# Five slices of the conditioning matrices: summed on GpSimd instead of multiplied as strips on TensorE

## The chip, the cores and the metric

One NeuronCore of a Trainium2 chip runs the whole program. The time is the device time of one execution in microseconds; lower is better. The kernel before took 1922.81 us (median of three runs, 1921.26 to 1925.93).

## The reference

Two transformer-like blocks run over 256 tokens of width 1024, in fp32. What the change touches is the conditioning: a vector per block is passed through silu and multiplied with a wide matrix, and the result is cut into shifts, scales and gates.

```
mod_l = jnp.split((jax.nn.silu(c) @ ada_w[l] + ada_b[l])[:, None, :], 6, axis=-1)          # first block, 1024 x 6144
mod = jnp.einsum('bd,dn->bn', c_act, w_ada[layer]) + b_ada[layer]                          # second block, two layers
z = modulate(rmsnorm(x, norm1_w[l]), mod_l[0], mod_l[1]) @ w_in[l] + b_in[l]               # the big input projection
```

Behind the input projection of the first block stand three branches (a long convolution, a Fourier mixing and a two-directional recurrent attention), a merge, and a mixture of experts; the second block has attention of three kinds, a dense feed-forward layer and a second mixture of experts.

## The kernel before

**Units.** Weights stream from device memory through a ring in SBUF that, in this part, is four slots of 4608 columns. A unit is one slot's worth: 512 columns of a matrix, all 1024 rows, laid out as eight row blocks side by side (4096 columns), and 512 spare columns behind them. The conditioning matrices of the first block (`ada0`) and of the second block's first layer (`ada1`) are 24 units, numbered 0 to 23 in `ADA_UNITS`. Units 0 to 3 are done first, since the input projection needs them. Units 4 to 23 are spread over the ten passes of the input projection (`PASSES`), two to a pass: pass p holds units 4 + 2p and 5 + 2p.

**A pass.** `in_pass` (L1003) writes TensorE's order: a piece of the projection, the first unit's strip product, a piece, the first unit's column products, a piece, the second unit's strip product, the last piece, the second unit's column products. Between them stands other work of the branches (`between`), in passes 1 to 3 the norm and the spectra of the filters, in pass 5 the gates of the recurrent attention, in passes 6 to 9 its heads. TensorE executes strictly in this order, and so does each other engine in its own.

**Two ways to do a unit.** `strip_rows` (L744) multiplies the unit on TensorE with the vector as weights: eight products of 128 rows by 512 columns into one PSUM bank that collects all units, and the unit is released at once. Units in `SUMMED` are done by DVE instead: `ada_sum` (L2171) scales each of the eight row blocks by its part of the vector and adds them up into the spare columns of the slot; `strip_columns` (L761) then lets TensorE sum over the partitions with 16 small products, which wait for DVE, and only then is the unit released. For units that are not summed `strip_columns` does nothing (but for units 0 to 3 and the last).

**Loads.** SP issues the loads in the order `LOADS`, three transfers to a unit, and ahead of each waits until the unit that held its slot is released. `unit_order` writes the order of releases, which must be TensorE's, and `unit_plan` assigns slots: the slot whose last unit is released first. Where the second unit of a pass is summed, its release stands behind that of the pass's own unit.

**GpSimd.** Its queue (L619) holds DMA issues and waits for them: one at the start, ten that wait for the first half of pass 1 (`half_mm` 2, L622) and bring rows of biases, gates and routers, then two groups that wait for the long convolution and the normalization behind it, and the index work of the experts. It computes nothing but four memsets of one element.

Of the kernel before, what the change touches and what calls it, by code (L numbers as in the profile page):

```python
# [9 lines left out]
ALU = mybir.AluOpType  # L10
# [4 lines left out]
P = 128  # L15
# [3 lines left out]
KD = D // P  # L19
# [173 lines left out]
ROWS = ("v", "vc", "o")  # L193
ADA_UNITS = [("ada0", u) for u in range(NA)] + [("ada1", u) for u in range(NA)]
SUMMED = (10, 11, 12, 13, 14, 17, 19)
LAST_STRIP = 2 * NA - 1
STRIPS_1 = 5
NROW = 2 * NA - 4
# [8 lines left out]
def unit_order():  # L207

    loads, releases = ADA_UNITS[0:4], ADA_UNITS[0:4]
    for p, name in enumerate(PASSES):  # L210
        a, b = ADA_UNITS[4 + 2 * p:6 + 2 * p]
        unit = ("in1", IN1_UNIT[name])
        loads = loads + ([unit] if unit not in loads else []) + [a, b]
        held = [unit] if name not in ("k", "v") else []
        early = 5 + 2 * p not in SUMMED and 5 + 2 * p < LAST_STRIP
        releases = releases + [a] + ([b] + held if early else held + [b])
    rest = [("merge", j) for j in range(6)] + [("out1", j) for j in range(2)]
    return loads + rest, releases + rest


LOADS, RELEASES = unit_order()
STAGES = ([("moe1", 6 * J1, 1), ("in2_0", 6, 0), ("ada2", 1, 0), ("out2_0", 2, 0)]
          + NCH * [("ada2", 1, 0), ("ff", 1, 0)] + [("in2_1", 6, 0), ("out2_1", 2, 0), ("moe2", 35 * E2, 1)])
# [97 lines left out]
PLAN = unit_plan()  # L321
# [59 lines left out]
def build(nc, A, blob_in, out):  # L381
    with ExitStack() as ctx:
        def sb(name, shape, dt=F32):
            return ctx.enter_context(nc.sbuf_tensor(name, shape, dt))
# [3 lines left out]
        def sem(name):  # L388
            if name not in sems:
                sems[name] = ctx.enter_context(nc.semaphore(name))  # L390
            return sems[name]
# [17 lines left out]
        cact = sb("cact", [P, 24])  # L409
# [29 lines left out]
        def const(name, n=P):  # L439
            o, w = CONST[name]  # L440
            return blob[0:n, o:o + w]
# [4 lines left out]
        def region(off, *shape):  # L446
            n = int(np.prod(shape))
            v = arena[:, off:off + n]
            if len(shape) == 1:
                return v  # L450
            names = "abcd"[:len(shape)]
            return v.rearrange(f"p ({' '.join(names)}) -> p {' '.join(names)}", **dict(zip(names, shape)))
# [29 lines left out]
        quad_full = [sem(f"quad{s}_full") for s in range(4)]  # L482
        quads = ring[:, :, :].rearrange("p s n -> p (s n)").rearrange("p (s n) -> p s n", s=4)
# [4 lines left out]
        DMA3 = 48  # L488
# [26 lines left out]
        def _(sp):  # L515
            def enter(entry):

                s, free, _ = entry
                if free:
                    sp.wait_ge(used, free)  # L520
                return s
# [15 lines left out]
            def straight(name, j):  # L537

                if (name, j) in SUMS_BEFORE:
                    sp.wait_ge(sem("ada_sum"), len(SUMMED) + SUMS_BEFORE[name, j])  # L540
                s = enter(PLAN[name][0][j])
# [35 lines left out]
            def gate_up_cell(name, step, k):  # L577

                job, c, width = moe_steps(name)[step]
                cell, free, _, _ = PLAN[name][0][step][k]  # L580
                sp.wait_ge(used, free)
                if name == "moe1":
                    src, n = A["gate_up_1"][job, k], 8 * E1H
                else:
                    src, n = A["gate_up_2"][job, c, k] if c < 2 else A["gate_up_last"][job, k], 2 * width
                sp.dma_start(cells[:, cell, 0:n], src).then_inc(cell_full[cell], 16)
# [32 lines left out]
        def _(pool):  # L619
            pool.dma_start(region(R_DEC, 2048), A["hy_decay"][0].rearrange("o d c -> (o d c)").partition_broadcast(P)  # L620
                           ).then_inc(sem("decay_in"), 16)
            pool.wait_ge(sem("half_mm"), 2)  # L622
            pool.dma_start(blob[:, NFILTER:NCONST], blob_in[:, NFILTER:NCONST]).then_inc(sem("rows_in"), 16)
            pool.dma_start(wmlg[:, :, :].rearrange("p k n -> p (k n)"), A["gate_columns"][:, :]).then_inc(sem("rows_in"), 16)
# [7 lines left out]
                           A["diff_subln_2"].rearrange("a b -> (a b)").partition_broadcast(P)).then_inc(sem("rows_in"), 16)  # L632
            pool.dma_start(posi[:, :], A["positions_2"][0].rearrange("(b p) -> p b", p=P), allow_slow_non_contiguous=True).then_inc(sem("rows_in"), 16)

            pool.wait_ge(sem("hy_u"), 3)
            pool.dma_start(lamr[:, :, :, :].rearrange("p a b c -> p (a b c)"),
                           A["diff_lambda_2"].rearrange("a b c -> (a b c)").partition_broadcast(P)).then_inc(sem("rows_in"), 16)
# [11 lines left out]
            for i, name in enumerate(("moe1", "moe2")):  # L649
# [4 lines left out]
                with pool.Else():  # L654
                    if name == "moe2":
# [8 lines left out]
                        n, first = SLOTS[name], SELECTED[name]  # L664
# [12 lines left out]
                    for t_ in range(2):  # L677
                        for b in range(NT):
                            dst = region((R_YA, R_YB)[t_], NT, D)[:, b, :]
# [8 lines left out]
        def _(pe):  # L688
# [7 lines left out]
            def mm_strips(dst, lhsT, rhs, start, stop):  # L696

                for q in range(4):
                    last = mm(dst[32 * q:32 * q + 32], lhsT[:, 32 * q:32 * q + 32], rhs, start=start, stop=stop)  # L699
                return last  # L700

            def unit(entry):

                s, _, n = entry
                pe.wait_ge(full[s], DMA3 * n)
                return s
# [4 lines left out]
            def ada_rows(g):  # L711

                pe.wait_ge(sem("ada_sum"), len(SUMMED) + 4 * g + 4)
                for q in range(4):
# [28 lines left out]

            def strip_rows(i):  # L744

                if i in SUMMED:
                    return
                name, u = ADA_UNITS[i]
                s, _, n = PLAN[name][0][u]
                if 0 < i <= 4:  # L750
                    pe.wait_ge(sem("strip_in"), i)
                pe.wait_ge(quad_full[s], DMA3 * n)
                at, rows = (0, 32) if i < 4 else (C_AT["c" if name == "ada0" else "c_2"] - (i - 4), NROW)
                for r in range(2):
                    for g in range(4):
                        k = 2 * g + r
                        last = mm(ps[32 * g:32 * g + rows, 2, :], cstrip[:, k, at:at + rows], quads[:, s, k * 512:(k + 1) * 512],  # L757
                                  start=r == 0 and i <= 4, stop=r == 1 and (i < 4 or i == LAST_STRIP))
                last.then_inc(sem("strip_mm") if i < 4 or i == LAST_STRIP else used, 1)

            def strip_columns(i):  # L761

                name, u = ADA_UNITS[i]
                s = PLAN[name][0][u][0]
                if i in SUMMED:
                    pe.wait_ge(sem("ada_sum"), SUMMED.index(i) + 1)
                    pe.wait_ge(sem("mod_in"), 1)
                    w, o, n = const("ones")[:, 0:1], SUMMED_AT + 4 * (i - 4), 1
                elif i < 4:
                    pe.wait_ge(sem("strip_in"), i + 1)  # L770
                    w, o, n = const("strips")[:, 0:C_AT["c"] + 1:C_AT["c"]], 8 * i, 2
                elif i == LAST_STRIP:
                    pe.wait_ge(sem("strip_in"), 5)
                    w, o, n = const("strips")[:, 0:NROW], 32, NROW
                else:
                    return
                for m in range(4):
                    if i == LAST_STRIP:
                        dst = ps[:, 3, o + m:o + m + 4 * NROW - 3:4]
                    else:  # L780
                        dst = ps[:, 3, o + n * m:o + n * m + n]
                    last = mm_strips(dst, quads[:, s, 4096 + m * P:4096 + (m + 1) * P], w, start=True, stop=True)
                last.then_inc(used, 1)
# [10 lines left out]
            pe.wait_ge(sem("ident_in"), 16)  # L794
            pe.wait_ge(sem("c_act"), 1)
            strip_rows(0)
            pe.wait_ge(sem("filter_h"), 1)
            mm(ps[0:64, 1, 0:T], fw2, fb, start=True, stop=True).then_inc(sem("filter_mm"), 1)
# [696 lines left out]
            for l in range(2):  # L1495
# [215 lines left out]
                if l == 0:  # L1711
                    for c, entry in enumerate(PLAN["ff"][0]):
                        s = unit(entry)
# [10 lines left out]
        def _(act):  # L1724
# [41 lines left out]
            def strip_in(i):  # L1766

                name, u = ADA_UNITS[i]
                s = PLAN[name][0][u][0]
                act.wait_ge(sem("strip_mm"), min(i, 4) + 1)  # L1770
                ac(quads[:, s, 4096:4608], ps[:, 2, :], ACT.Copy).then_inc(sem("strip_in"), 1)
# [28 lines left out]
            def z_in(name, half):  # L1800

                p = PASSES.index(name)
                act.wait_ge(*half_done(sem, p, half))
                dst, b0 = targets[name]
                for m in (2 * half, 2 * half + 1):
                    last = ac(dst[:, m, :], ps[:, half, (m % 2) * T:(m % 2 + 1) * T], ACT.Identity, bias=col("bz", b0 + m))
                last.then_inc(sem("z_in"), 1)
# [46 lines left out]
            for h, name in enumerate(("vh", "x1", "x2", "fn")):  # L1854
                z_in(name, 0)
                ml_exp(2 * h + 1)
                if h == 3:
                    strip_in(LAST_STRIP)
                z_in(name, 1)
# [1391 lines left out]
```

## Time and profile before

| what | value |
|---|---|
| median of three runs | 1922.81 us |
| span of the profiled execution, first to last instruction | 1921.8 us |
| TensorE busy | 1839.2 us (96%) |
| DVE busy | 686.0 us (36%) |
| ScalarE busy | 312.4 us (16%) |
| GpSimd busy | 26.5 us (1%) |
| granted clock, mean | 0.991 |

The profile is of one execution; its span is 1.0 us under the median of the timed runs. Times in the trace count from the span's first instruction. The in-passes run from 48.9 to 274.6 us.

### The profile page before, as it was taken

The page shows a single profiled execution, that of the slowest core. Times are in us where ns is not written, and L with a number is a line of the kernel's source. Part 1 is how long each engine was busy: PE and PEld are TensorE (multiplying, and loading weights), DVE is VectorE, ACT ScalarE, POOL GpSimd, SP SyncE. Part 2 cuts the span into 40 slices and gives each one's busy share as a digit, 9 for nine tenths or more (in the row PEclk, how much of TensorE's full clock was granted, in tenths as well). Part 3 has the DMA queues.
Part 4 walks back from the last instruction along what each step waited for, and adds up shares of the span by engine and source line. Part 5 has one row for each costly group of instructions (what it writes and reads, how often), then busy time and mean ns, then how long its engine had stood idle before and what let it go on. Part 6 is the DMA issues. An engine that isn't in the chain of part 4 may idle for free.

```text
span 1921.8 us, 39001 instructions
## 1 busy us (share of the span) xinstructions
PE 1839.2 (96%) x17396; PEld 1079.3 (56%) x17396; DVE 686.0 (36%) x1668; ACT 312.4 (16%) x729; POOL 26.5 (1%) x41
## 2 busy tenths in 40 slices
PE   6999989999888899999999999999999999999997
PEld 2655767885777555577776555343444444343443
DVE  3757772622433565433323553311011111111023
ACT  3221121001222324200001242100000010000001
POOL 0100000000000000000000000100000000000000
PEclk9999999999999999999999999999999999999999
DMA  9968743254699442477675323799999999999995
GB/s 356 366 228 301 268 156 128 89 178 167 251 396 369 154 162 102 154 246 256 221 258 173 131 104 124 297 399 420 410 419 409 416 411 405 420 413 415 409 416 216
DMA packets 156047, 538.84 MB, mean 280 GB/s; under 512 B 10016, under 2 KB 34944, under 8 KB 121712
## 3 DMA queue, kind: packets, MB, share of 16 engines
q1 hardware_dynamic: 149360, 509.15, 68.8%
q0 software_dynamic: 3728, 17.58, 2.6%
q10 hardware_dynamic: 2784, 9.53, 1.3%
q8 instruction: 140, 2.29, 0.5%
q14 instruction: 35, 0.29, 0.0%
HBM read 527.18 MB, written 12.19 MB: 281 GB/s over the span
## 4 chain that ended last, share of the span: by engine, by line
PE 88%; DVE 6%; DMA 2%; issue 2%; DVEq 1%; ACT 1%; SPq 0%; ACTq 0%
PE ps L1279 24%; PE ps L1315 12%; PE ps L1513 8%; PE ps L1225 8%; PE ps L1089 4%; PE ps L1207 4%; PE ps L1237 4%; PE ps L892 4%; PE ps L1291 3%; PE ps L1104 2%; PE ps L1333 2%; PE ps L1302 1%; PE ps L757 1%; PE ps L699 1%; DMA ring<-in_ada_w 1%
## 5 line engine op out<-in xcount | busy, mean ns | idle before, releaser
L1279 PE MATMUL ps<-ring,arena 128*32 128x512 f32 (+1 forms) x4608 | 459.1, 557 | 0.0
L1279 PEld LDWEIGHTS ps<-ring,arena 128*32 128x32 f32 x4608 | 148.9, 110 | 294.0 <-issue 289.1
L1315 PE MATMUL ps<-ring,arena 128*32 128x256 f32 x4224 | 232.1, 379 | 0.0
L1315 PEld LDWEIGHTS ps<-ring,arena 128*32 128x32 f32 x4224 | 137.3, 110 | 98.7 <-issue 12.0
L2864 DVE TENSOR_TENSOR arena<-arena,ps 128x256 f32<-128x256 f32 (+1 forms) x72 | 26.8, 373 | 391.0 <-ACT arena L1965 391.0
L1513 PE MATMUL ps<-ring,hT 128*128 128x512 f32 (+1 forms) x384 | 155.9, 556 | 1.1 <-DVE hT L2214 1.1
L1225 PE MATMUL ps<-hT,ring 128*128 128x256 f32 x704 | 153.8, 379 | 0.8 <-DVE hT L2214 0.8
L1225 PEld LDWEIGHTS ps<-hT,ring 128*128 128x128 f32 x704 | 133.6, 190 | 23.4 <-issue 5.7
L1513 PEld LDWEIGHTS ps<-ring,hT 128*128 128x128 f32 x384 | 69.5, 191 | 69.2 <-issue 67.3
L2758 DVE TENSOR_SCALAR arena<-ps,ga,mod 128x128 f32<-128x128 f32 (+1 forms) x64 | 20.8, 388 | 200.9 <-PE ps L1330 118.1
L1965 ACT ACTIVATE arena<-ps 128x256 f32<-128x256 f32 (+1 forms) x72 | 21.2, 367 | 422.0 <-PE ps L1279 422.0
L892 PE MATMUL ps<-hT,ring 128*128 128x256 f32 x384 | 88.1, 383 | 0.8 <-DVE hT L2214 0.8
L1089 PE MATMUL ps<-hT,ring 128*128 128x256 f32 x384 | 84.9, 379 | 1.9 <-DMA ring<-in_w_branch 1.9
L892 PEld LDWEIGHTS ps<-hT,ring 128*128 128x128 f32 x384 | 71.4, 190 | 17.6 <-issue 6.6
L1089 PEld LDWEIGHTS ps<-hT,ring 128*128 128x128 f32 x384 | 72.6, 190 | 12.1 <-DMA ring<-in_w_branch 2.4
L1237 PE MATMUL ps<-ring,arena 128*128 128x512 f32 x176 | 78.4, 596 | 0.0
L1291 PE MATMUL ps<-ring,arena 128*32 128x128 f32 x2048 | 62.9, 276 | 13.0 <-issue 12.6
L1291 PEld LDWEIGHTS ps<-ring,arena 128*32 128x32 f32 x2048 | 57.7, 111 | 17.2 <-issue 15.0
L2184 DVE SCALAR_TENSOR_TENSOR arena<-ring,cact,arena 128x512 f32<-128x512 f32 x84 | 63.1, 752 | 6.3
L2292 DVE SCALAR_TENSOR_TENSOR grow<-arena,colv,grow 128x189 f32<-128x189 f32 (+2 forms) x160 | 62.1, 429 | 6.3 <-issue 0.4
L2705 DVE TENSOR_TENSOR arena<-arena,ps 128x256 f32<-128x256 f32 x22 | 9.3, 421 | 146.1 <-ACT arena L1907 146.1
L1923 ACT ACTIVATE arena<-ps,mod,ga 128x128 f32<-128x128 f32 (+1 forms) x64 | 23.2, 442 | 230.0 <-PE ps L1330 130.9
(427 smaller groups left out, 1801.2 us busy)
## 6 DMA issues: line engine op xcount, KB each, us to landing
ring<-in_gate_up SPq DMA_DIRECT2D x160, 1024.0 KB, 14.0
ring<-in_down SPq DMA_DIRECT2D x104, 1024.0 KB, 14.6
ring<-in_gate_up_last SPq DMA_DIRECT2D x64, 768.0 KB, 14.4
ring<-in_w_ada SPq DMA_DIRECT2D x48, 768.0 KB, 6.1
ring<-in_w_in SPq DMA_DIRECT2D x36, 768.0 KB, 7.6
ring<-in_ada_w SPq DMA_DIRECT2D x24, 768.0 KB, 9.3
ring<-in_w_ada SPq DMA_DIRECT2D x24, 512.0 KB, 7.1
ring<-in_w_in SPq DMA_DIRECT2D x12, 1024.0 KB, 7.4
```

What stands on the lines that cost most here:

```text
L892: last = mm(ps[:, half, (i % 2) * T:(i % 2 + 1) * T], quads[:, s, k * 512 + i * P:k * 512 + (i + 1) * P], src[:, k, :], start=k == 0, stop ...
L1089: last = mm(ps[:, 2 * (n % 2), i * T:(i + 1) * T], w512(s, k, m * P, P), hT[:, k, :], start=k == 0, stop=k == KD - 1)
L1104: last = mm(ps[:, 2 * (n % 2) + 1, i * T:(i + 1) * T], ring[:, s, o:o + P], z[:, y0 + c, :], start=c == 0, stop=c == NBR - 1)
L1207: last = mm(ps[:, 2 * b + half, :], src[:, k, b * P:(b + 1) * P], w512(slots_[half], k), start=k == 0, stop=k == KD - 1)
L1225: m_ = mm(ps[:, hb, i * cols:(i + 1) * cols], ring[:, s, o:o + P], src[:, k, :], start=k == 0, stop=k == KD - 1)
L1237: m_ = mm(ps[:, base + 2 * b + half, :], region(R_AT, 2, T)[:, hb, b * P:(b + 1) * P], ring[:, s, o:o + 512], start=first and hb == 0, sto ...
L1279: last = mm(ps[32 * q:32 * q + 32, base + t_, 0:2 * n], src[:, k, 32 * t_:32 * t_ + 32], w[:, q], start=k == 0, stop=k == KD - 1)
L1291: last = mm(ps[32 * q:32 * q + 32, bank, t_ * P:(t_ + 1) * P], src[:, k, 32 * t_:32 * t_ + 32], w[:, t_ // 2, q], start=k == 0 and t_ == 0 ...
L1315: last = mm(ps[32 * q:32 * q + 32, bank + t_ // 2, (t_ % 2) * 256:(t_ % 2 + 1) * 256], rows[:, t_, o:o + 32], cells[:, cell, r * D + q * 2 ...
L1513: last = mm(ps[:, b, 0:w], hT[:, k, b * P:(b + 1) * P], w512(entry[0], k, 0, w, w), start=k == 0, stop=k == KD - 1)
L2184: last = v.scalar_tensor_tensor(acc, w, cact[:, c + k:c + k + 1], acc, ALU.mult, ALU.add)
L2292: v.scalar_tensor_tensor(acc[:, a, ro, co], grids[a][:, ri, ci], tap(b, (dr + 1) * 3 + dc + 1), acc[:, a, ro, co], ALU.mult, ALU.add)
```

## The change

Five units, 5, 7, 9, 15 and 21 (the second units of passes 0, 1, 2, 5 and 8), are taken from the strip products and put into a new list, `POOLED`. For each, GpSimd waits for the unit's load, multiplies the whole slot with the vector in one instruction (4096 elements per partition), then adds its halves three times (2048, 1024 and 512 elements), the last into the spare columns, with a drain ahead of each addition. TensorE does the same 16 column products as for a unit of `SUMMED`, and waits for GpSimd's semaphore. The release of these units moves behind the last piece of their pass, and the pass's own unit is now released ahead of them. In GpSimd's queue the sum of unit 5 stands ahead of the ten DMA issues, the other four behind them.

```diff
@@ -193,6 +193,7 @@
 SUMMED = (10, 11, 12, 13, 14, 17, 19)
+POOLED = (5, 7, 9, 15, 21)
 LAST_STRIP = 2 * NA - 1
@@ -212,7 +213,7 @@
         held = [unit] if name not in ("k", "v") else []
-        early = 5 + 2 * p not in SUMMED and 5 + 2 * p < LAST_STRIP
+        early = 5 + 2 * p not in SUMMED + POOLED and 5 + 2 * p < LAST_STRIP
         releases = releases + [a] + ([b] + held if early else held + [b])
@@ -619,6 +620,22 @@
             pool.dma_start(region(R_DEC, 2048), A["hy_decay"][0].rearrange("o d c -> (o d c)").partition_broadcast(P)
                            ).then_inc(sem("decay_in"), 16)
+            def pool_sum(i):
+
+                name, u = ADA_UNITS[i]
+                s, _, n = PLAN[name][0][u]
+                pool.wait_ge(quad_full[s], DMA3 * n)
+                c, w = 0 if name == "ada0" else 16, quads[:, s, 0:KD * 512]
+                nc.gpsimd.tensor_tensor(w.rearrange("p (k n) -> p k n", k=KD), w.rearrange("p (k n) -> p k n", k=KD),
+                                        cact[:, c:c + KD].unsqueeze(2).to_broadcast([P, KD, 512]), ALU.mult)
+                for n in (2048, 1024, 512):
+                    pool.drain()
+                    dst = quads[:, s, 4096:4608] if n == 512 else w[:, 0:n]
+                    last = nc.gpsimd.tensor_tensor(dst, w[:, 0:n], w[:, n:2 * n], ALU.add)
+                last.then_inc(sem("pool_sum"), 1)
+
+            pool.wait_ge(sem("c_act"), 1)
+            pool_sum(POOLED[0])
             pool.wait_ge(sem("half_mm"), 2)
...
             pool.dma_start(posi[:, :], A["positions_2"][0].rearrange("(b p) -> p b", p=P), allow_slow_non_contiguous=True).then_inc(sem("rows_in"), 16)
 
+            for i in POOLED[1:]:
+                pool_sum(i)
             pool.wait_ge(sem("hy_u"), 3)
@@ -743,7 +762,7 @@
             def strip_rows(i):
 
-                if i in SUMMED:
+                if i in SUMMED + POOLED:
                     return
@@ -762,8 +781,11 @@
                 s = PLAN[name][0][u][0]
-                if i in SUMMED:
-                    pe.wait_ge(sem("ada_sum"), SUMMED.index(i) + 1)
+                if i in SUMMED + POOLED:
+                    if i in POOLED:
+                        pe.wait_ge(sem("pool_sum"), POOLED.index(i) + 1)
+                    else:
+                        pe.wait_ge(sem("ada_sum"), SUMMED.index(i) + 1)
                     pe.wait_ge(sem("mod_in"), 1)
```

## Rows read from the trace of the kernel before

**Rows 1.** The page: busy time by engine, and TensorE's busy tenths in 40 slices
```profile
PE 1839.2 (96%) x17396; PEld 1079.3 (56%) x17396; DVE 686.0 (36%) x1668; ACT 312.4 (16%) x729; POOL 26.5 (1%) x41
...
PE   6999989999888899999999999999999999999997
```

**Rows 2.** TensorE's timeline, passes 0 to 2: start us, us, engine line op, count
```profile
61.53 1.91 PE L757 MATMUL ps<-ring,cstrip 128*20 128x512 f32 x16
63.38 3.72 PE L892 MATMUL ps<-hT,ring 128*128 128x256 f32 x16
...
85.08 3.72 PE L892 MATMUL ps<-hT,ring 128*128 128x256 f32 x16
...
98.42 3.60 PE L926 MATMUL ps<-arena,blob 128*128 128x512 f32 x8
...
107.25 3.72 PE L892 MATMUL ps<-late,ring 128*128 128x256 f32 x16
```

**Rows 3.** TensorE's timeline, passes 5 and 8 (in brackets: idle before, releaser)
```profile
166.42 0.43 PE L699 MATMUL ps<-blob,ring 128*32 128x1 f32 x32
...
172.26 3.70 PE L888 MATMUL ps<-ring,hT 128*128 128x512 f32 x8
176.91 0.46 PE L953 MATMUL ps<-blob,late 64*128 64x64 f32 x4 [0.95 <-DVE late L2401]
...
244.76 3.72 PE L892 MATMUL ps<-hT,ring 128*128 128x256 f32 x16
```

**Rows 4.** DVE, two-input instructions: one of the timeline; one line's shortest/median/longest ns
```profile
278.09 1.22 DVE L2477 TENSOR_TENSOR arena<-arena 128x1024 f32<-128x1024 f32 x1
...
L2394 DVE TENSOR_TENSOR_SCAN late<-late x6: 679/740/1212, 169.8 to 175.4; 32x256 f32<-32x256 f32 x4, 32x512 f32<-32x512 f32 x2
```

**Rows 5.** SP's issues of units 5, 15 and 21 (last parts), and their landings
```profile
L527 SPq DMA_DIRECT2D ring<-in_ada_w x1: 1908/1908/1908, 43.7 to 43.7; - x1
DMA to landing us min/median/max: 12.1/12.1/12.1
...
L527 SPq DMA_DIRECT2D ring<-in_w_ada x1: 488/488/488, 153.9 to 153.9; - x1
DMA to landing us min/median/max: 7.9/7.9/7.9
...
L527 SPq DMA_DIRECT2D ring<-in_w_ada x3: 367/488/494, 222.0 to 223.0; - x3
DMA to landing us min/median/max: 4.6/6.2/7.0
```

**Rows 6.** GpSimd's timeline: the first and the last of the ten DMA issues
```profile
78.12 0.56 POOL L623 DMA_DIRECT2D blob<-in_tables  x1 [76.10 <-PE ps L892]
...
83.64 0.72 POOL L633 DMA_DIRECT2D posi<-in_positions  x1
```

**Rows 7.** TensorE's timeline at the merge
```profile
284.61 7.17 PE L1089 MATMUL ps<-hT,ring 128*128 128x256 f32 x32 [1.95 <-DMA ring<-in_w_branch]
```

**Rows 8.** A wait of TensorE, and the stretches from 492 (PEclk: granted clock)
```profile
493.14 0.52 PE L699 MATMUL ps<-msk,blob 128*32 128x16 f32 x24 [3.76 <-DVE msk L2673]
...
492.00:496.00 4.00, 2.86 (x35) 2.83 (x36) 2.82 (x20) 0.77 (x5) 0.00 (x0) 0.54 0.18 71
496.00:499.00 3.00, 3.00 (x14) 2.82 (x14) 2.14 (x9) 0.00 (x0) 0.00 (x0) 0.50 0.01 3
```

**Rows 9.** DVE's timeline: convolution taps, filter norm, gate chain, causal mask
```profile
76.93 6.72 DVE L2292 SCALAR_TENSOR_TENSOR grow<-arena,colv,grow 128x189 f32<-128x189 f32 x16
...
85.26 6.73 DVE L2292 SCALAR_TENSOR_TENSOR grow<-arena,colv,grow 128x189 f32<-128x189 f32 x16
...
93.02 0.17 DVE L2345 TENSOR_SCALAR kn<-ps 128x8 f32<-128x8 f32 x1
...
168.36 0.68 DVE L2382 SCALAR_TENSOR_TENSOR late<-late 64x512 f32<-64x512 f32 x1 [1.14 <-ACT late L1849]
...
231.87 0.70 DVE L2450 TENSOR_TENSOR xn<-xn,blob 128x512 f32<-128x512 f32 x1
```

## The prediction

> **What bounds the kernel now.** Read the busy line and the slices first: TensorE is busy 96% of the span and above nine tenths in almost every slice, while GpSimd has 26.5 us of work in 1921.8 [rows 1]. The change lies in the ten in-passes (48.9 to 274.6 us), so the next view is the TensorE timeline there. In passes 0 and 1 the groups follow one another without a gap: strip product 61.53, piece 63.38, and so on; no idle time stands behind them [rows 2]. So in this stretch a microsecond taken from TensorE's order is won and a microsecond of waiting in it is lost; weights come from a ring that holds a few units, so later stages cannot give a delay back. The question is then only whether each GpSimd sum is ready when TensorE asks for it.
>
> **What is removed and added on TensorE.** The strip product of a unit costs 1.84 us (61.53 to the next piece at 63.38) [rows 2]. In its place, one piece later, stand 16 small column products: 0.43 us busy, at 166.42 [rows 3]; I take 0.4. Five units: 5 x 1.84 = 9.2 us off, 5 x 0.4 = 2.0 us on, if nothing is waited for.
>
> **The price of one GpSimd sum.** It handles 4096 + 2048 + 1024 + 512 = 7680 elements per partition in four instructions. The trace has no elementwise GpSimd row, so it is bounded by DVE's two-input rows. The fastest is the 128x1024 TENSOR_TENSOR, 1.22 us or 1.19 ns an element: 9.2 us a sum. The slowest is the scan, 1.212 us for 32x512 or 2.37 ns: 18.2 us a sum [rows 4]. I take 18.2: GpSimd's rows here are memsets of one element and DMA issues, so nothing shows it to match DVE, and four instructions with a drain ahead of three of them add to either end.
>
> The Trainium skill's page "GPSIMD Engine Reference", section "3.1 Elementwise — side-by-side cycle accounting", gives a measured 4497 ns for a 2048-element fp32 tensor_tensor on GpSimd against 2293 ns on DVE; DVE's row here is of the page's size (1.22 us for 1024), GpSimd's no run here shows. By the page a sum would be an estimated 16.9 us, and the total below would come out some 5 us lower.
>
> **Where each sum lies.** All times of before; s is how late TensorE has become.
> Unit 5 (pass 0): its last part is issued at 43.7 and lands 12.1 later, 55.8 [rows 5]. GpSimd is free; the sum ends at 74.0. TensorE asks after the second half's last piece, which ends at 67.1 and comes 1.84 earlier: 65.3. It waits 8.7. s = -1.84 + 8.7 + 0.4 = 7.3.
> Unit 7 (pass 1): the remaining sums stand in GpSimd's queue behind ten DMA issues that wait for pass 1's first half; they run from 78.12 to 84.36 [rows 6]. So the sum starts at 84.4 + 7.3 = 91.7, though its data land earlier, and ends at 109.9. TensorE asks when the piece of 85.08 has ended (88.7) [rows 2]: 88.7 - 1.84 + 7.3 = 94.2. It waits 15.7. s = 21.6.
> Unit 9 (pass 2): sum from 109.9 to 128.1; TensorE asks at 110.9 (piece of 107.25) - 1.84 + 21.6 = 130.7 [rows 2]. No wait: s = 20.2. The margin is 2.6 us.
> Unit 15 (pass 5): lands at 153.9 + 7.9 = 161.8 [rows 5], so 182.0 with s; sum ends at 200.2. TensorE asks at 176.0 (piece of 172.26) - 1.84 + 20.2 = 194.4: waits 5.8. Before, TensorE stood there 0.95 us for DVE's gates and went on at 176.91 [rows 3]; now it goes on at 200.6, s = 23.7.
> Unit 21 (pass 8): lands at 223.0 + 7.0 = 230.0 [rows 5], 253.7 with s; sum ends at 271.9; TensorE asks at 248.3 (piece of 244.76) [rows 3] - 1.84 + 23.7 = 270.2: waits 1.7, s = 24.0.
>
> **What moves with it.** In-pass units are now released before the summed slice, so a few loads take other slots; loads that follow a summed slice wait for it on SP, but they were prefetched by about a pass, and TensorE's own lateness moves their need as much. The ten DMAs of GpSimd bring rows used only from pass 3 on, which is late by s too, and its DMAs behind the sums wait for work far later; both cost nothing. The first merge load now waits for unit 22, not 23: TensorE's wait of 1.95 us for its last part [rows 7] goes, next late is TensorE itself. s = 22.0.
>
> **The clock.** Behind a wait of 3.76 us TensorE's granted clock was 0.54 in 492 to 496 and 0.50 in 496 to 499 (1.2 instead of 2.4 GHz) [rows 8]: about 0.46 x 4 + 0.5 x 3 = 3.3 us of work lost. The waits of 8.7, 15.7 and 5.8 us are longer. Bounds: nothing, if other work hides it, and 3.3 each; I take 3.3 each, 9.9, because TensorE is the bound right behind all three.
>
> **Sum.** 22.0 + 9.9 = 31.9 us later: 1953.7 us of span; the median of the runs is 1.0 above the profiled span (1922.81 against 1921.8), so 1955.
>
> **Rivals.**
> (a) *DVE and GpSimd stand in each other's way.* DVE instructions with two tiles in SBUF stop for a whole GpSimd instruction. The first of a sum would be 4096 x 2.37 = 9.7 us long. Three places [rows 9]: the convolution from 85.26 (about 92.6 now) falls on unit 7's sum, and the filter norm behind it (93.02) could come as late as 135, when TensorE asks for it at 98.42 + 21.6 = 120.0: 0 to 15 us, I take 7. The gate chain (168.36, now 188.6) falls on unit 15's: the product ends at 191.7, 3.1 late, and three adds (8.5 us) may come between its steps: 8 us more than the wait already counted. The causal mask of pass 8 (231.87, now 255.6) stands until 263.4: 8 us, less the 1.7 it hides. Together about 21: 1976. For it: all three are forms with two SBUF tiles. Against it: the 16 taps from 76.93 ran beside the ten GpSimd DMA issues in 6.72 us, those of 85.26 without them in 6.73; but DMA issues are not elementwise work.
> The Trainium skill's page "SBUF — State Buffer", section "Who interferes with whom", states this rule for two-input DVE instructions against a GpSimd instruction that reads SBUF; no run here shows it.
> (b) *GpSimd as fast as DVE*, 9.2 us a sum. Unit 5 is ready (65.0 against 65.3). Unit 7 ends at 84.4 - 1.5 + 9.2 = 92.1 against 85.4: 6.7 us of waiting and 3.3 of clock. The rest wait for nothing: -1.5 -1.5 +10 -1.5 -1.5 -1.95 = +2: 1925, no change.
> (c) *Faster than before.* All waits vanish: 4 x (1.84 - 0.4) + 1.95 = 7.7 us off (unit 15 gives nothing, DVE's gates end when they did), 1915. The place that decides is unit 7: its wait is the sum less 2.5 us, so for a gain of 5.8 us the sum must take under 4.4 us, 0.57 ns an element, half of DVE's row. Nothing speaks for that.
> (d) *GpSimd slower still*, 25 us a sum: units 5, 7, 15 and 21 wait 6.8 us more each, and unit 9 6.8 less its margin, 4.2: 1986.
>
> **How the numbers follow.** Forecast 0.50, (a) 0.32, (b) 0.06, (c) 0.04, (d) 0.08. What counts as no change is 0.3%, 5.8 us. Slower: 0.50 + 0.32 + 0.08 = 0.90; same: 0.06; faster: 0.04. The range takes in (a) with its 15 us end (1984); below, it ends at 1928, just above the 9.2 us sum.
>
> **What would show it.** In the changed profile: GpSimd rows of some 9.7, 4.9, 2.4 and 1.2 us; TensorE waiting for GpSimd ahead of the column products of units 5, 7 and 15, longest at 7; its clock at half behind them; pass 2 starting near 111. For (a): single DVE taps of the convolution many microseconds long. The forecast is wrong if a sum takes under 9 us, or if GpSimd begins unit 7 before its ten DMA issues.

## The result, and the profile after

The changed kernel takes 1974.28 us (median; 1970.38 to 1977.28) against 1922.03 for the kernel before on the same chip: ratio 1.0269 [1.0251, 1.0286], slower by 52 us. The forecast of 1955 is missed by 19 us. The time lies within the range, 2 us from the 1976 of rival (a); how much of that closeness is luck is said further down.

The profiled execution took 1973.94 us, span 1972.1, 50.3 longer than before. The page, busy line and granted clock [rows 1]:

```profile
PE 1837.2 (93%) x17476; PEld 1084.5 (55%) x17476; DVE 740.0 (38%) x1668; ACT 312.9 (16%) x729; POOL 104.2 (5%) x61
...
PEclk9879889999999999999999999999999999999999
```

TensorE's work is nearly the same; DVE executes the same 1668 instructions and is busy 54 us longer. GpSimd has 77.7 us more, five sums of about 15.5 us. Its groups by shape (count, busy us, mean ns of one, idle before):

```profile
L629 POOL TENSOR_TENSOR ring<-ring,cact 128x4096 f32<-128x4096 f32 x5 | 35.3, 7061 | 183.4 <-DMA ring<-in_w_ada 129.4 <-DMA ring<-in_ada_w 54.0
L634 POOL TENSOR_TENSOR ring<-ring 128x2048 f32<-128x2048 f32 x5 | 22.7, 4534 | 2.7 <-issue 2.3
```

The product takes 1.72 ns an element, the additions 2.2 to 2.8 (those of 1024 and 512 elements, 2500 and 1423 ns, are left out here). TensorE's waits (us in all, times, longest):

```profile
PE ps L718 <- POOL ring L634: 27.6, 3, 15.2
PE ps L1012 <- DVE arena L2463: 11.4, 1, 11.4
...
PE ps L948 <- DVE kn L2367: 7.0, 1, 7.0
...
PE ps L975 <- DVE late L2423: 5.2, 1, 5.2
```

One line names GpSimd, three name DVE. Where they lie shows in TensorE's timeline (its lines answer to [rows 2, 3, 7]):

```profile
72.19 0.60 PE L718 MATMUL ps<-blob,ring 128*32 128x1 f32 x32 [8.85 <-POOL ring L634]
...
109.49 0.61 PE L718 MATMUL ps<-blob,ring 128*32 128x1 f32 x32 [15.18 <-POOL ring L634]
...
110.88 5.16 PE L914 MATMUL ps<-late,ring 128*128 128x256 f32 x16
...
128.56 6.54 PE L948 MATMUL ps<-arena,blob 128*128 128x512 f32 x8 [7.03 <-DVE kn L2367]
...
141.93 0.43 PE L718 MATMUL ps<-blob,ring 128*32 128x1 f32 x32
...
208.75 0.43 PE L718 MATMUL ps<-blob,ring 128*32 128x1 f32 x32 [3.58 <-POOL ring L634]
214.43 0.69 PE L975 MATMUL ps<-blob,late 64*128 64x64 f32 x4 [5.25 <-DVE late L2423]
...
287.80 3.35 PE L1012 MATMUL ps<-arena,xn 128*128 128x129 f32 x14 [11.35 <-DVE arena L2463]
...
298.95 0.43 PE L718 MATMUL ps<-blob,ring 128*32 128x1 f32 x32
```

TensorE waits for the sums of units 5, 7 and 15, and not for those of 9 (141.93) and 21 (298.95). The spectrum product of pass 2 is 30.1 us later than before (98.42), the head of pass 8 50.7 later, and the end 50.3: all that is lost is lost by 288. The head of pass 8 in the kernel before:

```profile
237.11 1.80 PE L990 MATMUL ps<-arena,xn 128*128 128x129 f32 x14 [0.41 <-DVE arena L2441]
```

GpSimd's timeline of the changed kernel [rows 6]:

```profile
56.00 7.01 POOL L629 TENSOR_TENSOR ring<-ring,cact 128x4096 f32<-128x4096 f32 x1 [54.00 <-DMA ring<-in_ada_w]
63.25 8.88 POOL L634 TENSOR_TENSOR ring<-ring 128x2048 f32<-128x2048 f32 x3 [0.23 <-issue]
85.64 0.61 POOL L640 DMA_DIRECT2D blob<-in_tables  x1 [13.51 <-PE ps L914]
...
91.96 7.07 POOL L629 TENSOR_TENSOR ring<-ring,cact 128x4096 f32<-128x4096 f32 x1
101.06 8.38 POOL L634 TENSOR_TENSOR ring<-ring 128x2048 f32<-128x2048 f32 x3 [2.02 <-issue]
109.39 7.19 POOL L629 TENSOR_TENSOR ring<-ring,cact 128x4096 f32<-128x4096 f32 x1
...
271.06 7.01 POOL L629 TENSOR_TENSOR ring<-ring,cact 128x4096 f32<-128x4096 f32 x1 [62.36 <-DMA ring<-in_w_ada]
278.21 8.65 POOL L634 TENSOR_TENSOR ring<-ring 128x2048 f32<-128x2048 f32 x3
```

And DVE's; taps, filter norm and mask are those of [rows 9]:

```profile
89.83 9.57 DVE L2305 COPY grow<-colv 128x256 f32<-128x256 f32 x2
99.47 27.83 DVE L2314 SCALAR_TENSOR_TENSOR grow<-arena,colv,grow 128x189 f32<-128x189 f32 x16
...
128.34 0.17 DVE L2367 TENSOR_SCALAR kn<-ps 128x8 f32<-128x8 f32 x1
...
270.67 7.68 DVE L2318 SCALAR_TENSOR_TENSOR arena<-arena,colv,grow 128x256 f32<-128x256 f32 x2
278.43 4.83 DVE L2472 TENSOR_TENSOR xn<-xn,blob 128x512 f32<-128x512 f32 x1
```

The pair of convolution steps ahead of the mask, in the kernel before:

```profile
230.91 0.88 DVE L2296 SCALAR_TENSOR_TENSOR arena<-arena,colv,grow 128x256 f32<-128x256 f32 x2
```

Lay the timelines of GpSimd and DVE beside each other. Sixteen taps that took 6.73 us take 27.83 under the sums of units 7 and 9, and two copies that took 0.50 take 9.57. The same pair, which now begins at 270.67, ends at 278.35, when the product of 271.06 to 278.07 has ended. The mask begins at 278.43, just behind the start of the next addition, and lasts 4.83 (before 0.70). Pair and mask are each stopped for one GpSimd instruction.

**The ledger of the 50.3 us.** The waits for sums make 27.6. The waits for DVE beyond those of before make 7.0 + (5.25 - 0.95) + (11.35 - 0.41) = 22.2. Strips and column products give back five times 1.84 - 0.40, 7.2, and the merge's wait, which is gone, 1.95. Together 40.7; 9.6 are left. They lie in TensorE's groups, which took longer behind the waits (3.72 us before, 5.16 from 110.88 on; 3.60 before, 6.54 from 128.56 on). The size fits: from the first piece of pass 0 to the merge TensorE was busy 225.7 us before and 228.7 after, although strips and column products make 7.2 less, so its other groups took 10.2 longer. The stretches there (busy us of PE, PEld, DVE, ACT and POOL with counts, granted clock, DMA share, GB/s):

```profile
109.00:113.00 4.00, 3.51 (x101) 3.14 (x102) 4.00 (x2) 0.00 (x0) 4.00 (x2) 0.50 0.39 110
128.50:134.00 5.50, 5.44 (x7) 2.35 (x8) 5.05 (x15) 0.00 (x0) 0.00 (x0) 0.50 0.00 1
```

The granted clock was 0.50, the lower level (1.2 GHz). Whether these 9.6 us cost the kernel anything is another question; run f1 below takes it up.

### The profile page after: what moved, and what is told of

It reads as the page before. It is cut to its first block, busy times and chain, and to the rows that moved or that the text cites. A ratio compares the mean times of both kernels' runs of the same rounds, so it can differ in the third digit from the quotient of the medians.

```text
span 1972.1 us, 39204 instructions
## 1 busy us (share of the span) xinstructions
PE 1837.2 (93%) x17476; PEld 1084.5 (55%) x17476; DVE 740.0 (38%) x1668; ACT 312.9 (16%) x729; POOL 104.2 (5%) x61
## 4 chain that ended last, share of the span: by engine, by line
PE 83%; DVE 8%; DVEq 3%; DMA 2%; ACT 2%; issue 2%; SPq 0%; POOL 0%; ACTq 0%; POOLq 0%
PE ps L1301 23%; PE ps L1337 12%; PE ps L1247 8%; PE ps L1535 8%; PE ps L1111 4%; PE ps L1229 4%; PE ps L1259 4%; PE ps L1313 3%; PE ps L914 2%; PE ps L1126 2%; PE ps L1355 2%; DVE grow L2314 1%; DVEq L2316 1%; DMA ring<-in_ada_w 1%; PE ps L1324 1%
## 5 line engine op out<-in xcount | busy, mean ns | idle before, releaser
L2314 DVE SCALAR_TENSOR_TENSOR grow<-arena,colv,grow 128x189 f32<-128x189 f32 (+2 forms) x160 | 84.0, 566 | 6.3 <-issue 0.4
## 6 DMA issues: line engine op xcount, KB each, us to landing
ring<-in_down SPq DMA_DIRECT2D x104, 1024.0 KB, 15.5
ring<-in_ada_w SPq DMA_DIRECT2D x24, 768.0 KB, 10.9
```

What stands on the lines that cost most here:

```text
L2314: v.scalar_tensor_tensor(acc[:, a, ro, co], grids[a][:, ri, ci], tap(b, (dr + 1) * 3 + dc + 1), acc[:, a, ro, co], ALU.mult, ALU.add)
```

## The experiments

Two theories. *Ports*: what was lost beyond the waits for the sums is DVE standing still while GpSimd reads SBUF. *Waits*: DVE's lateness follows from TensorE's waits and clock alone. Ratios are against the kernel before on the same chip, with 95% intervals. The diffs are against the changed kernel unless said otherwise; `...` marks what is left out.

**One unit at a time.** Where its sum isn't waited for, only DVE can lose time.

```diff
-POOLED = (5, 7, 9, 15, 21)
+POOLED = (21,)
+POOL_EARLY = 0
...
```

`POOL_EARLY` is the number of sums that stand ahead of the ten DMA issues; the loops that use it are shown with the second experiment. For units 9 and 15 it is 0 too, for unit 5 it is 1.

> Only unit 21 (pass 8) is summed by GpSimd; the other four are strip products again. Before, its data landed at 230.0 and TensorE asks at 246.4; a sum took 15.7 us in the changed kernel, so TensorE finds it ready or waits under 1 us. Theory 'waits' (the loss is TensorE waiting for sums, and its clock): nothing is lost, 1.4 us are saved on TensorE and 1.95 at the merge: about 1919. Theory 'shared port' (a DVE instruction with two tiles in SBUF stands still for a whole GpSimd instruction): the causal mask of pass 8 (128x512, 0.7 us alone) stands 7 us or more, TensorE waits some 9 to 11 us for the head's weights and loses 2 us of clock: 1929 to 1933.

1931.71 us, ratio 1.0039 [1.0021, 1.0057]. DVE's timeline of this kernel, the mask:

```profile
239.86 4.83 DVE L2474 TENSOR_TENSOR xn<-xn,blob 128x512 f32<-128x512 f32 x1
```

TensorE's, the first head of pass 8:

```profile
249.23 2.06 PE L1014 MATMUL ps<-arena,xn 128*128 128x129 f32 x8 [11.36 <-DVE arena L2465]
```

GpSimd's, the sum:

```profile
231.28 7.01 POOL L630 TENSOR_TENSOR ring<-ring,cact 128x4096 f32<-128x4096 f32 x1 [147.04 <-DMA ring<-in_w_ada]
239.36 8.94 POOL L635 TENSOR_TENSOR ring<-ring 128x2048 f32<-128x2048 f32 x3 [1.07 <-issue]
```

TensorE never waits for this sum, and yet the wait of 11.4 us at the mask is there whole, with no earlier wait that the kernel before doesn't have: ports. The same edit with 9, with 15 and with 5:

> Only unit 9 is summed by GpSimd, in whole instructions. Its data land at 84.6 when the ten DMA issues are done, the sum ends near 101, TensorE asks at 109: no wait for the sum. Theory 'waits': 1.4 us saved, about 1920. Theory 'shared port': the convolution of 85.3 to 92.9 gets one step between two GpSimd instructions, the filter norm behind it comes near 107 instead of 93, TensorE asks at 98.4: it waits some 8 us and loses 2 of clock: about 1930.

1932.20 us, 1.0046 [1.0030, 1.0063]. TensorE's timeline:

```profile
109.79 2.93 PE L950 MATMUL ps<-arena,blob 128*128 128x512 f32 x3 [9.71 <-DVE kn L2369]
```

DVE's:

```profile
85.23 8.72 DVE L2320 SCALAR_TENSOR_TENSOR arena<-arena,colv,grow 128x256 f32<-128x256 f32 x2
...
94.60 13.94 DVE L2316 SCALAR_TENSOR_TENSOR grow<-arena,colv,grow 128x189 f32<-128x189 f32 x16
```

Unit 9, the one that the forecast had at no wait and that cost none for its sum, costs 9 us alone, through the filter norm that stands behind the convolution on DVE. Ports again.

> Only unit 15 is summed by GpSimd, in whole instructions. Its data land at 161.8, the sum ends near 178, TensorE asks at 174. Theory 'waits': 3.6 us of waiting, of which the wait for the gates behind it (0.95) and the strip product (1.84) take a part, and 2 of clock: about 1925. Theory 'shared port': DVE's gate chain (two-input steps from 168.4 on) stands behind the product and the additions, TensorE waits some 5 us more: about 1930.

1931.54 us, 1.0043 [1.0025, 1.0061]. TensorE's timeline:

```profile
177.81 0.61 PE L720 MATMUL ps<-blob,ring 128*32 128x1 f32 x32 [5.65 <-POOL ring L635]
182.66 0.68 PE L977 MATMUL ps<-blob,late 64*128 64x64 f32 x4 [4.25 <-DVE late L2425]
```

DVE's, the scans of the gates:

```profile
168.67 9.62 DVE L2418 TENSOR_TENSOR_SCAN late<-late 32x512 f32<-32x512 f32 x3
```

Both kinds of wait in turn: 5.65 us for the sum, then 4.25 for gates whose three scans took 9.62 us beside the additions (2.73 without).

> Only unit 5 is summed by GpSimd, in whole instructions. TensorE waits 8.9 us for the sum as in the changed kernel; DVE's scaling of the context rows and its first convolution come late by 4 to 5 us in that wait and cost nothing more. Later passes are as before, and DVE there still has its free time ahead of the first sum of pass 3: -1.4 + 8.9 and 2 of clock: about 1931.

1929.77 us, 1.0045 [1.0030, 1.0060]. TensorE waits 8.82 us for the sum. DVE's norm of pass 0 took 5.65 us for its two instructions (1.42 before), inside that wait, and nothing waits for it. By the ratios the four single units cost 7.5 to 8.8 us each, 33 together. Unit 7 wasn't run alone; to all five 18 us are missing. The traces, one execution each, put it otherwise: from the first piece of pass 0 to the first product of the merge 228.3 us passed before and 281.1 in the changed kernel, and units 21, 9, 15 and 5 alone add 13.1, 10.2, 10.1 and 10.5 to it, which leaves 9. So what unit 7 costs is known by difference only, as something from 9 to 18 us.

**Sum 7 ahead of the DMA issues.** If its 15.2 us of waiting were what counts, starting it earlier should give most of them back.

```diff
+POOL_EARLY = 2
-            pool_sum(POOLED[0])
+            for i in POOLED[:POOL_EARLY]:
+                pool_sum(i)
...
-            for i in POOLED[1:]:
+            for i in POOLED[POOL_EARLY:]:
```

> The changed kernel with the sum of unit 7 moved ahead of the ten DMA issues in GpSimd's queue. Its data land at 71.9 and the first sum ends at 72.1, so it ends near 88, before TensorE asks (94): the wait of 15.2 us goes. Theory 'waits': the time falls by those 15.2 and some 2 of clock, to about 1957. Theory 'shared port': the sums of 5, 7 and 9 now stand almost back to back from 56 to 110, DVE's convolution gets through only between them, and the filter norm behind it comes near 125 to 130 all the same, while TensorE asks near 104: the wait moves there. About 1968 to 1975.

1973.61 us, 1.0257 [1.0235, 1.0279], not distinguishable from the changed kernel. TensorE's timeline:

```profile
114.01 2.79 PE L930 MATMUL ps<-arena,blob 128*32 128x512 f32 x12 [27.80 <-DVE late L2238]
```

DVE's:

```profile
74.08 30.68 DVE L2316 SCALAR_TENSOR_TENSOR grow<-arena,colv,grow 128x189 f32<-128x189 f32 x16
104.84 7.13 DVE L2320 SCALAR_TENSOR_TENSOR arena<-arena,colv,grow 128x256 f32<-128x256 f32 x2
```

The wait for sum 7 is gone, and so is the one for the filter norm, 15.18 and 7.03 us in the changed kernel. In their place TensorE waits 27.80 us for the norm of the context rows, which stands behind this chain on DVE, sixteen taps of 30.68 us and a pair of 7.13. The expectation by ports had the time right and named another place, the filter norm. The wait has changed its name and got no shorter.

**GpSimd nearly as busy, but reading nothing.** The product and additions give way to six memsets with a drain ahead of each, about 13 us a unit, the longest 3.52. This kernel leaves the five sums out.

```diff
-                nc.gpsimd.tensor_tensor(w.rearrange("p (k n) -> p k n", k=KD), ...
-                for n in (2048, 1024, 512):
+                for n in (4096, 4096, 2048, 2048, 1024, 512):
                     pool.drain()
-                    last = nc.gpsimd.tensor_tensor(dst, w[:, 0:n], w[:, n:2 * n], ALU.add)
+                    last = nc.gpsimd.memset(w[:, 0:n] if n > 512 else quads[:, s, 4096:4608], 0.0)
```

> The changed kernel with the product and the additions replaced by six memsets of 4096, 4096, 2048, 2048, 1024 and 512 elements: the sums are left out, GpSimd only writes. Theory 'shared port' (the second read interface): two-input DVE instructions keep their lengths (taps 0.42 us, mask 0.7), TensorE's waits for the filter norm, the gates and the mask fall back to 0 to 1 us; about 22 us and 5 of clock less than the changed kernel if the memsets take as long as a sum (1945), less still if they are shorter (1920 to 1930). Copies from SBUF to SBUF may still stretch. Theory 'waits': with memsets as long as a sum the time stays near 1974.

1942.78 us, 1.0100 [1.0078, 1.0122]. This kernel's DVE lines of taps, mask and copies (shortest, median and longest ns):

```profile
L2311 DVE SCALAR_TENSOR_TENSOR grow<-arena,colv,grow x160: 406/416/482, 70.6 to 390.6; 128x189 f32<-128x189 f32 x80, 128x192 f32<-128x192 f32 x40, 128x252 f32<-128x252 f32 x40
...
L2469 DVE TENSOR_TENSOR xn<-xn,blob x8: 684/693/693, 207.4 to 290.1; 128x512 f32<-128x512 f32 x8
...
L2302 DVE COPY grow<-colv x20: 255/288/3707, 70.0 to 383.9; 128x256 f32<-128x256 f32 x20
```

TensorE's waits in it:

```profile
PE ps L715 <- POOL ring L631: 21.4, 2, 20.5
```

No tap and no mask is stretched, and the waits at norm and mask are gone; that for the gates fell from 5.25 us to 2.5. In the changed kernel the longest tap took 7.23 us. The waits for the units stay (21.4), about the 21 us by which the median still lies above the kernel before. Half of that isn't the length of a sum: ahead of the first memset of unit 7 GpSimd itself stood 10.15 us (last section). With e1 this shows ports for the two-input DVE instructions: it is GpSimd's reading that stops them.

The Trainium skill's page "SBUF — State Buffer", section "Who interferes with whom", says that a DVE instruction with two SBUF inputs collides with a GpSimd instruction that reads SBUF and not with one that only writes; these two runs agree (4.83 us for the mask, against 0.69).

**The sum in small pieces.** Unit 21 alone, as in e1, its product as 8 instructions of 512 elements, its additions as 7.

```diff
+                for k in range(KD):
+                    nc.gpsimd.tensor_tensor(w[:, k * 512:(k + 1) * 512], w[:, k * 512:(k + 1) * 512],
+                                            cact[:, c + k:c + k + 1].to_broadcast([P, 512]), ALU.mult)
...
+                    for a in range(0, n, 512):
+                        dst = quads[:, s, 4096:4608] if n == 512 else w[:, a:a + 512]
+                        last = nc.gpsimd.tensor_tensor(dst, w[:, a:a + 512], w[:, n + a:n + a + 512], ALU.add)
```

> As only unit 21, but each GpSimd instruction is cut into pieces of 512 elements: 8 products and 7 additions. Theory 'shared port', held for one instruction: a DVE instruction waits for one piece at most (7.0 us / 8 = 0.9 for a product, 1.2 for an addition), the mask comes some 2 us late, TensorE waits 0 to 3 us: 1918 to 1924. If the two engines share the port by bandwidth instead, cutting changes nothing: 1929 to 1933 as with whole instructions. Theory 'waits': about 1919.

1924.58 us, 1.0010 [0.9994, 1.0027], not distinguishable from the kernel before, though the sum is longer (18.5 us of work against 16.0). The interval just overlaps that of e1; the trace is plainer. The longest mask took 1.47 us, and of the wait of 11.36 us there is left:

```profile
PE ps L1016 <- DVE arena L2467: 3.9, 1, 3.9
```

At this place the price is set by how long a single GpSimd instruction is, and not by how long the sum is. Then all five so:

> The changed kernel, all five units, with GpSimd's instructions cut into pieces of 512 elements. Theory 'shared port, held for an instruction': the sums get longer (18.5 us as in the run with unit 21 alone), so the waits for units 5 and 7 grow by 2 to 3 us each; DVE passes between the pieces, so the filter norm comes by 120 to 122, and the wait for it (7.0), the gates' (5.2) and the mask's (11.4) shrink to some 0, 2 and 4: about 1958 to 1963. Theory 'waits': longer sums only, 1978 or more.

1956.21 us, 1.0160 [1.0139, 1.0180]: 18 us of the 52 come back by the medians, 21 by the ratios, about what DVE's waits had cost in the changed kernel (22.2). The trace is of the longest of the four executions (1964.12). In it the wait for the filter norm is gone. DVE's taps, still disturbed:

```profile
90.98 22.29 DVE L2316 SCALAR_TENSOR_TENSOR grow<-arena,colv,grow 128x189 f32<-128x189 f32 x16
```

TensorE's longest group of waits, that for the sums, stays:

```profile
PE ps L720 <- POOL ring L636: 30.9, 4, 16.4
```

This is close to the forecast's main case (1955), which had the waits for the sums and nothing from DVE, though in the trace TensorE still waits 3.7 us for the gates.

**The clock.** Useless products of 256 columns (0.44 us each) fill six waits of TensorE, so that its clock doesn't fall: 17 ahead of the filter norm's reader, 12 ahead of the gates, 28 ahead of the first head of pass 8, and 22, 38 and 8 ahead of the column products of units 5, 7 and 15.

```diff
+                    busy(17, 3, T)
...
+                busy(12, 3, T)
...
+                    busy(28, 3, T)
...
+                busy({5: 22, 7: 38, 15: 8}.get(a + 1, 0), 3, T)
```

> The changed kernel with products of no use put into TensorE's order ahead of its six long waits (22 before the column products of unit 5, 38 of unit 7, 8 of unit 15, 17 before the filter norm, 12 before the gates, 28 before the first head of pass 8; 0.38 us each), so that it works while it waits. Only the granted clock changes. If what follows the waits lost time to the clock as the rows behind them show (matmul groups 1.5 to 3 us longer at five places), about 10 us come back: 1964. If the clock costs nothing because other engines end last there, nothing comes back: 1974.

1973.04 us, 1.0257 [1.0236, 1.0279]; mean clock 0.993 against 0.977 in the profiled executions. By the medians 1 us comes back, by the ratios 2. The spans of the two profiled executions differ by 5 (1967.1 against 1972.1), but both begin pass 0 at 47.24 and reach the first product of the merge at 327.75 and 328.39: only 0.6 us lie in the passes, and the rest behind them, where the two kernels are alike. That isn't the 10 that a price by the lost clock would give back. TensorE's timeline at pass 8:

```profile
287.21 2.78 PE L1016 MATMUL ps<-arena,xn 128*128 128x129 f32 x14 [2.37 <-DVE arena L2468]
```

DVE's:

```profile
260.17 17.76 DVE L2319 SCALAR_TENSOR_TENSOR grow<-arena,colv,grow 128x189 f32<-128x189 f32 x16
```

GpSimd's:

```profile
266.04 7.02 POOL L629 TENSOR_TENSOR ring<-ring,cact 128x4096 f32<-128x4096 f32 x1 [58.86 <-DMA ring<-in_w_ada]
```

TensorE was faster, so unit 21's load and sum came 5 us earlier (266.04 for 271.06), and now met the taps; the head of pass 8 began at 287.21, where it had been 287.80. GpSimd's and DVE's chain ends last here, and what TensorE gains ahead of it is given back in front of it. One reserve: the fillers outlasted what they covered, by some 0.6 us at unit 5, 0.9 at the gates and most at unit 7, where they end at 109.40 and the sum at 107.25:

```profile
92.83 16.57 PE L713 MATMUL ps<-blob 128*128 128x256 f32 x76
...
98.71 8.54 POOL L634 TENSOR_TENSOR ring<-ring 128x2048 f32<-128x2048 f32 x3 [0.99 <-issue]
```

So ahead of pass 8 the clock was worth these 5 us or more; shorter fillers were not tried.

**A better place.** Unit 9's sum on DVE, in its idle time (edit of the kernel before):

```diff
+SUMMED = (9, 10, 11, 12, 13, 14, 17, 19)
...
+            ada_sum(*ADA_UNITS[9])
```

> The kernel before, with unit 9 summed by DVE instead of by GpSimd: ahead of the step for which DVE was idle 10.5 us (101.4 to 111.9). Eight steps, 6.3 us, ready near 108; TensorE asks near 109. By the theory of the shared port this is the cheaper engine: the step takes 6.3 us of DVE's free time instead of 15.5 us of GpSimd during which DVE's two-input steps stand still. TensorE saves 1.4 us: about 1920.5. If the loss came from the column products or the changed order of slots and not from GpSimd, this version would lose too.

1920.24 us, 0.9993 [0.9979, 1.0006]: no difference. DVE's sum took 6.3 us, and TensorE took the result at 111.49 without a wait. This version has the column products and the later release of unit 9 as f3 has them, so it isn't by these that f3 lost 9 us. With unit 21 in pieces on GpSimd as well, and 8 fillers ahead of pass 8:

> As before, and unit 21 by GpSimd in pieces of 512 elements, with 8 products of no use ahead of the first head of pass 8 so that TensorE's clock holds in its wait. From the run with unit 21 in pieces: a wait of 3.9 us, of which the fillers cover 3; 1.7 us of clock come back; unit 9 gives 1.4: 1919 to 1922, the same as the kernel before or a little less.

1922.69 us, 1.0009 [0.9997, 1.0022]: again no difference. No version tried beats the kernel before by more than the measurement can tell.

## Why the prediction missed its main case, step by step

- **The price of a sum**, 18.2 us: measured 15.5 of work, 15.7 to 17.5 with the gaps. About right. The Trainium skill's "GPSIMD Engine Reference", section "3.1 Elementwise — side-by-side cycle accounting", gives 4497 ns for a 2048-element addition. The row of that size here, 4534, agrees; the product took 1.72 ns an element, below the estimated 2.2 that the page's figure makes.
- **The waits for sums.** Unit 5: 8.7 forecast, 8.85 measured (a shorter sum, but TensorE asked 2 us earlier). Unit 7: 15.7 and 15.18; the ten DMA issues ahead of it in GpSimd's queue were the right reason, 85.64 to 91.96. Unit 9: none, none. Unit 15: 5.8 and 3.58, by the shorter sum. Unit 21: 1.7 and none, since TensorE came late, from the mask. In all 31.9 and 27.6.
- **The merge.** Its wait of 1.95 us for w_branch went, as forecast, but the reason given, the new order of unit 21, isn't shown. In e1, e2 and g2, which have that order, a wait of 1.1 to 1.6 us stays; with the old order it is 2.2 in g3, 3.2 and 3.6 in f3 and f4, and 0.3 in g1.
- **The step that failed** is a term that the likeliest case put at nothing, DVE's delay: it let DVE go on at its own pace beside GpSimd. Measured, TensorE waited 22.2 us longer for DVE. The forecast rested this on two rows, taps beside GpSimd's DMA issues (6.72 us) and without them (6.73). It said itself that DMA issues are not elementwise work; that was the reason not to let these rows decide. In e4 taps ran beside the same issues at the same 6.72 us, and in e1 the same kind of taps took 13.54 beside a product: the rows were true and said nothing of the matter. The three places that rival (a) named were the places. Its sizes: filter norm 7 forecast, 7.0 measured; gates 8 and 4.3; mask 6.3 and 10.9, because a pair of the convolution stood for the product and the mask then for the first addition; 21 and 22.2 together. That the sum and the time (1976 and 1974) agree so closely is luck: 7 was the middle of a range of 0 to 15, gates and mask err in opposite directions, and the waits for the sums were 4 us shorter than forecast. With the rows on the DMA issues left aside, nothing in the traces put the main case (0.50) ahead of rival (a) (0.32).
- **The clock**, 3.3 us behind each of three waits, 9.9: mis-sized, as far as f1 shows it. The granted clock did fall to 0.50 there, and the groups took 9.6 us longer in the ledger; but f1 got 1 to 2 us back in the time, and 0.6 in the passes of its trace. The step took TensorE for the bound right behind these waits; up to pass 8 it was (unit 21's sum came 5 us earlier in f1), and at pass 8 another chain set the time.
- **Rivals (b) to (d)** needed a sum of 9.2 us or less, or of 25; at 15.5 none holds.

Left open: what unit 7 costs alone, what the clock costs with fillers that end in time, and why f2's taps were still stretched.

## What to carry to other kernels

An engine that the profile shows idle is not free if its work stops a busy one: here GpSimd's reads of SBUF stopped DVE. Price an offload to GpSimd in the DVE instructions that fall inside it. Look at what stands in DVE's queue ahead of the next result that TensorE asks for, and count up to one GpSimd instruction of delay for each GpSimd instruction that this chain meets. If the work has to go there, short instructions cost less: all five sums in pieces cost 34 us instead of 52, and unit 21's alone nothing that the timing could tell. A cost of TensorE's clock counts only as far as TensorE is the next thing waited for; ask at each later meeting point which chain ends last.

## What the runs showed of the hardware that was not expected

- Copies and scalings with one SBUF input also stop: a copy of 0.29 us took 9.37 in the changed kernel, and 3.71 in e4, beside memsets that read nothing; the two scalings of the norm took 5.65 in g3 (1.42 before).
- GpSimd pays little for the collision within an instruction (its product as one instruction took 7.01 to 7.40 us in every run that shows one), but it can be held ahead of the next: 4.70 us before the first addition in f3, and in e4 10.15 us before the first memset of unit 7, which began at 97.19, just after DVE's convolution had ended at 96.73:

```profile
97.19 25.54 POOL L631 MEMSET ring<- 128x4096 f32 x12 [10.15 <-issue]
```

A drain stands between; which of the two held it was not tried.
- Cutting into pieces doesn't always let DVE in between: in f2 one tap took 8.04 us beside the eight products of unit 7 (8.15 us), while beside unit 21's products no mask took over 1.37. What decides between the two stayed open, but the place is always the same. The tap began 0.8 us before the first product, while GpSimd's last DMA issue ran. In the changed kernel, e3, f1 and f3, too, the product that follows the ten DMA issues directly met a DVE instruction that had begun 1.0 to 2.9 us before it and stood until it ended: a copy of 9.37 us, a tap of 10.23, convolution steps of 9.14 and 8.33. Unit 9's eight products in f2, with no DMA issue just ahead, held no tap over 1.48.
